# The order of the sixteen matmuls in a half-size product

**Profiler page.** One profiled execution on the slowest core, in us unless ns is written; L12 is line 12 of the kernel. 1 busy time (PEld: TensorE's weight loads), 2 busy tenths in 40 slices (PEclk: granted clock), 3 DMA queues, 4 the chain that ended last, 5 costly groups with the idle time before them and its releaser, 6 DMA issues.

```text
span 4933.0 us, 93340 instructions; the slowest of 8 cores (4922.2 to 4933.0 us)
## 1 busy us (share of the span) xinstructions
PE 4748.8 (96%) x37442; PEld 3622.0 (73%) x37442; DVE 2680.0 (54%) x4270; ACT 1025.6 (21%) x2123; POOL 1134.8 (23%) x1143
## 2 busy tenths in 40 slices
PE   4999999999999999999999999999999999999997
PEld 2777877778665877868687777877666658788785
DVE  5654545461546845727565454547444467457376
ACT  3110101156245100101420110104101351001013
POOL 0422323220000422404152232323000004224040
PEclk8999999999999999999999999999999999999999
DMA  5476766653331444434456666764444224444435
GB/s 125 82 130 112 137 114 132 121 93 69 86 87 27 86 78 86 86 72 90 76 109 112 122 126 115 138 111 77 83 78 98 74 36 85 78 86 86 83 70 114
DMA packets 98888, 465.02 MB, mean 94 GB/s; under 512 B 8992, under 2 KB 27680, under 8 KB 62624
## 3 DMA queue, kind: packets, MB, share of 16 engines
q0 software_dynamic: 69392, 402.71, 45.6%
q1 hardware_dynamic: 29072, 56.34, 3.4%
HBM read 836.53 MB, written 25.18 MB: 175 GB/s over the span
## 4 chain that ended last, share of the span: by engine, by line
PE 83%; DMA 8%; DVE 3%; issue 2%; ACT 2%; POOL 1%; SPq 0%; DVEq 0%; POOLq 0%; ACTq 0%
PE ps L569 24%; PE ps L505 17%; PE ps L507 17%; PE ps L406 10%; DMA pool_sb<-w 6%; PE ps L615 5%; PE ps L687 2%; PE ps L631 2%; PE ps L704 2%; PE ps L460 1%; DMA pool_sb<-wo 1%; PE ps L475 1%; PE ps L470 1%; DMA pool_sb<-wqT 1%; POOL pool_sb L1507 0%
## 5 line engine op out<-in xcount | busy, mean ns | idle before, releaser
L505 PE MATMUL ps<-h_sb,pool_sb 128*128 128x257 bf16 x5440 | 1230.7, 273 | 21.6 <-DVE pool_sb L1163 8.6
L569 PE MATMUL ps<-pool_sb 128*128 128x384 bf16 (+1 forms) x8448 | 1230.2, 308 | 16.2 <-POOL pool_sb L1553 12.7
L507 PE MATMUL ps<-h_sb,pool_sb 128*128 128x256 bf16 x5440 | 1230.9, 274 | 0.0
L569 PEld LDWEIGHTS ps<-pool_sb 128*128 128x128 bf16 x8448 | 822.1, 97 | 421.4 <-issue 20.1
L505 PE MATMUL ps<-pool_sb 128*128 128x257 bf16 x4080 | 935.0, 274 | 22.7 <-DVE t_sb L1236 22.0
L507 PE MATMUL ps<-pool_sb 128*128 128x256 bf16 x4080 | 934.8, 273 | 0.0
L1036 DVE SCALAR_TENSOR_TENSOR x_sb<-ps,x_sb 128x384 f32<-128x384 f32 (+1 forms) x768 | 388.0, 512 | 651.9 <-PE ps L569 651.4
L505 PEld LDWEIGHTS ps<-h_sb,pool_sb 128*128 128x128 bf16 x5440 | 535.1, 98 | 98.7 <-issue 24.1
L406 PE MATMUL ps<-h_sb,pool_sb 128*128 128x384 bf16 (+1 forms) x3648 | 546.2, 311 | 60.2 <-DVE h_sb L1096 48.1
L1507 POOL DMA_DIRECT2D pool_sb<-w x304 | 169.9, 560 | 1798.4 <-PE ps L569 934.4
L507 PEld LDWEIGHTS ps<-h_sb,pool_sb 128*128 128x128 bf16 x5440 | 524.3, 96 | 77.9
(11 more groups left out here) (155 smaller groups left out, 4489.8 us busy)
## 6 DMA issues: line engine op xcount, KB each, us to landing
pool_sb<-w POOLq DMA_DIRECT2D x208, 1024.0 KB, 8.5
pool_sb<-w POOLq DMA_DIRECT2D x64, 576.0 KB, 6.6
pool_sb<-wk POOLq DMA_DIRECT2D x16, 1024.0 KB, 9.5
pool_sb<-wqT POOLq DMA_DIRECT2D x16, 1024.0 KB, 9.4
pool_sb<-wv POOLq DMA_DIRECT2D x16, 1024.0 KB, 9.6
pool_sb<-wo POOLq DMA_DIRECT2D x16, 1024.0 KB, 10.2
pool_sb<-conv_cv POOLq DMA_DIRECT2D x16, 1024.0 KB, 13.5
pool_sb<-w POOLq DMA_DIRECT2D x16, 768.0 KB, 7.3
```

Source lines behind the costliest of these rows:

```text
L505: e.matmul(PS[:, 2 * p, 0:HW], lhs[:, kc, :], rhs[:, kc, 0:HW], start=start and kc == 0, stop=stop and kc == 7, skip_group_check=True)
L507: i = e.matmul(PS[:, 2 * p + 1, 0:HW - 1], lhs[:, kc, :], rhs[:, kc, HW:HT], start=start and kc == 0, stop=stop and kc == 7, skip_group_ch ...
L569: i = e.matmul(out[:, :n], W[:, hc, d % 2 * 128:d % 2 * 128 + 128], HID[:, hc, t0:t0 + n], start=hc == 0, stop=hc == size - 1)
```

**Timings so far.**

| what | value |
|---|---|
| time, median of 3 runs | 4939.7 us (4936.83 to 5392.84) |
| time of the profiled execution | 4934.51 us |
| its span, slowest core | 4933.0 us (cores 4922.2 to 4933.0) |
| PE busy | 4748.8 us, 96% of the span |
| weight loads (PEld) | 3622.0 us, 73%, 37442 loads for 37442 matmuls |
| DVE, ACT, POOL busy | 2680.0, 1025.6, 1134.8 us |
| matmuls of line 505, of line 507 | 9520, 9520 (5440 with h_sb and 4080 without, each) |
| mean granted clock of the cores | 0.990 to 0.992 |
| chain that ended last | PE 83%, DMA 8%, DVE 3% |

**Computes.**

```python
def swiglu(h, w13, w2):
    gate, up = jnp.split(h @ w13, 2, axis=-1)      # (B, S, D_FF) each
    return (jax.nn.silu(gate) * up) @ w2

for i in range(DEPTH):
    x = x + 0.5 * swiglu(rmsnorm(x, ffn1_norm[i]), ffn1_w13[i], ffn1_w2[i])
    ...
    x = x + 0.5 * swiglu(rmsnorm(x, ffn2_norm[i]), ffn2_w13[i], ffn2_w2[i])
```

**Patch.** Inside one product the two loops change places. Before, each of the eight weight tiles is used for the first token half and then for the second; after, all eight are used for the first half and then all eight again for the second. The operands, the number of instructions and the order of the sums in each bank are the same.

```diff
         def product(p, lhs, rhs, start, stop, event):
 
-            for kc in range(8):
-                e.matmul(PS[:, 2 * p, 0:HW], lhs[:, kc, :], rhs[:, kc, 0:HW], start=start and kc == 0, stop=stop and kc == 7,
-                         skip_group_check=True)
-                i = e.matmul(PS[:, 2 * p + 1, 0:HW - 1], lhs[:, kc, :], rhs[:, kc, HW:HT], start=start and kc == 0,
-                             stop=stop and kc == 7, skip_group_check=True)
+            for half, n in ((0, HW), (1, HW - 1)):
+                for kc in range(8):
+                    i = e.matmul(PS[:, 2 * p + half, 0:n], lhs[:, kc, :], rhs[:, kc, half * HW:half * HW + n],
+                                 start=start and kc == 0, stop=stop and kc == 7, skip_group_check=True)
             i.then_inc(mm.sem, mm.up(*event))
```

**Predicted.** The prediction took TensorE as the bound where the change acts; 4939.7 us less 3 us, a tenth of a possible 30 us from shorter matmul steps, gave about 4937 us, range 4900 to 4962 us.

**After the run.** New time over old: 0.9958, so close to no change.

The changed kernel is a little faster: the ratio of its time to that of the kernel before is 0.9958, with a 95% interval of 0.9939 to 0.9976. Of 4939.7 us that is about 21 us less (12 to 30), near 4919 us. The medians of all 18 executions of each, 4958.89 us after and 4969.57 us before, hold executions in which one half of the chip ran at a lower clock; the ratio leaves those out. The profiled execution took 4920.02 us, the spans of its cores 4904.3 to 4918.5 us, at granted clocks of 0.990 to 0.992, as before.

A forecast was written before the change was run, and what follows sets the result against it.

The forecast's parts named there:

- The bound: In the products of lines 505 and 507, TensorE itself was said to be the bound: 2166 us, 44% of the span.
- Holding a weight tile for two matmuls brings nothing: In the products, a weight load already stands hidden before every matmul, so changing weights each time loses nothing: 0 us.
- The prediction's way to a slower kernel: In the products, new weights draw more power, clock falls from 1.00 to 0.96: 90 us, 5030 us; slower by over 2%: 0.06.
- The size of the step: In the products, 110.7 ns a step against line 460's 109.1: 30 us over 19040 matmuls, a tenth counted, 3 us.
- VectorE, ScalarE and the transfers see the same times: Around the products, sums into each bank, waits and the end signal stay put, so these see no change.

**Why the prediction was right, and what it mis-sized.**

**The main cause.** The kernel is faster by a ratio of 0.9958 (0.9939 to 0.9976), because the token tiles of a product no longer follow each other end to start. Three of the seven products read summed tokens, four the original ones. With the order of the token tiles changed alone, weights and banks left as before, the ratio was 0.9963 (0.9948 to 0.9979) and the mean step inside the products the same as with the whole change: 110.1 ns against 110.7 (products on the original tokens) and 112.4 (on the summed tokens). In matmuls run by themselves a step costs 2.3 ns more (111.5 against 109.2) when a token tile begins in the 16 bytes in which the one before ended. Rows of 513 elements, read as 257 and then 256, do that 14 times in each product on the summed tokens, and 8 or 6 times in one on the original tokens, where only the two halves of a row touch. With the rows' bases on multiples of 16 bytes that is 3 x 14 + 2 x 8 + 2 x 6 = 70 times in a chunk, 11900 in 170 chunks, at 2.3 ns an estimated 27 us. The traces of the kernel before bear the count out step by step: in the products on the second half of the original tokens the two halves of the fourth row meet at a multiple of 16 bytes, and the step that follows takes 108.4 and 109.0 ns, where the steps after touching pairs take 111.7 to 113.4 (means over all cores). Reading all first halves and then all second ones leaves gaps of half a row and more, and no such case. The estimate fits the summed tokens better than the original ones: 16.4 us against 17.7 us that their steps gave, and 10.9 us against 6.4. Single steps of the changed kernel, too, reach up to 113.3 ns with no tile beginning where the last ended, so the addresses of two neighbouring tiles have a further effect, whose rule stays open.

The Trainium skill, "SBUF — State Buffer", section "Specifications (TRN2)", gives SBUF lines of 16 bytes, asks for at least two hits in a line for full bandwidth, and says that each cross to a new line pays a penalty. The traces agree with the 16 bytes. They don't show that penalty in a tile that is read without gaps, eight elements to a line: one of 256 elements at a multiple of 16 bytes takes 109.2 ns, and what costs here is to begin in the line in which the last tile ended.

**The bound: right.** The prediction took TensorE as the bound and the step of one matmul as what is left to change. PE busy fell by 23.1 us (4748.8 to 4725.7), and the chain that ended last kept its shares (PE 83%, DMA 8%).

**Holding a weight tile for two matmuls brings nothing: right.** With only the weights changed to a new tile for every matmul, the steps stayed at 110.7 and 112.4 ns. The prediction's way to a slower kernel, new weights that draw more power and a granted clock of 0.96 in the products, did not come: the mean granted clock of the cores stayed at 0.990 to 0.992. No run measured the power. The Trainium skill, "SBUF — State Buffer", section "Who interferes with whom", counts two independent read ports for TensorE, one for the moving operand and one for weight loads. The traces agree as far as they go: no choice of weight tile changed a step.

**The size of the step: the failed term.** The prediction compared 110.7 ns in the products with 109.1 ns in the 256-column matmuls on the memory tokens (line 460), 30 us over 19040 matmuls, and then counted a tenth of it, 3 us. About 21 us (12 to 30) came in the time. Three things were wrong in that step. The sample of 110.7 ns was taken from a product on the original tokens; those on the summed tokens, 8160 of the 19040 matmuls, ran at 112.4. The page before had the hint: 1230.7 us for 10880 matmuls are 113.1 ns each, 935.0 us for 8160 are 114.6. The difference was looked for in banks and weights, neither of which moves a step. And the addresses of the token tiles, named only as a reason to discount the 30 us, were the main cause of it: with the summed tokens read from multiples of 16 bytes, and the order untouched, their step was 109.1 ns, an estimated 0.4 ns of the fall being a column left out of every second matmul. The range of 4900 to 4962 us took in the result because it was wide enough for all of the 30 us; the sum behind 4937 us did not have the mechanism.

**VectorE, ScalarE and the transfers see the same times: nearly.** VectorE was busy for 2680.0 us before and 2679.5 after, ScalarE for 1025.6 and 1024.8. The waits are not quite the same. Over the eight cores of the two profiled executions, the distances between neighbouring matmuls inside and between products, waits left out, add up to 25.3 us less (17.7 in the products on the summed tokens, 6.4 in the others, 1.2 between products). The time from the first matmul to the last fell by 16.4 us only (4883.0 to 4866.6). The distances over 150 ns from a product's last matmul to whatever matmul comes next grew from 72.5 to 79.9 us, and the rest by some 2 us. A part of that stands in the waits of the slowest core for the weights of the cross-attention's work on the memory tokens, which is done between products (line waited for: us, times, longest us). The kernel before:

```profile
PE ps L470 <- DMA pool_sb<-wqT: 4.8, 4, 1.7
PE ps L475 <- DMA pool_sb<-wo: 3.1, 6, 1.2
...
PE ps L460 <- DMA pool_sb<-wv: 0.9, 3, 0.4
PE ps L460 <- DMA pool_sb<-wk: 0.8, 2, 0.5
```

The kernel after:

```profile
PE ps L475 <- DMA pool_sb<-wo: 6.7, 6, 2.2
PE ps L470 <- DMA pool_sb<-wqT: 3.6, 3, 2.1
PE ps L460 <- DMA pool_sb<-wk: 3.6, 2, 2.1
...
PE ps L460 <- DMA pool_sb<-wv: 1.3, 2, 0.9
```

Together 9.6 us before and 15.2 us after; as a mean over the eight cores 7.6 and 10.5 us. That the products come to an end sooner and the transfers don't land sooner would explain it, and is not shown. From core to core the 72.5 and 79.9 us spread by some 5 us (standard deviation), so how the giving back divides stays open, and its size is not clear of the noise: the 25.3 us of the steps lie within the 12 to 30 us of the time. With the summed tokens at multiples of 16 bytes it was about 19 us in the time (12 to 26) for 25 us in the steps.

**What to carry to other kernels.**

Where TensorE is busy 96% of the time, read the distance between two starts, not the length of a matmul, and do it for each kind of operand apart: a mean hides that one kind costs 1.7 ns more. Give the rows of a moving operand a length that is a multiple of 16 bytes and cut them at such multiples, or read the pieces in an order in which none begins in the 16 bytes where the last one ended. Holding a weight tile for two matmuls or changing it each time, and alternating two banks or staying in one for eight matmuls, made no difference here and is free to follow other needs. Of a gain on the bounding engine a part can come back as waits on transfers.

**What the runs showed of the hardware.**

- The distance between two matmuls that wait for nothing was 109.2 ns for 256 columns at the full clock, in one bank or two, with held or new weights. The Trainium skill, "TensorE: Matmul & The Clock Gate", section "Back-to-back issue gap", gives N / 2.4 + 2.5 ns at the full clock for an isolated matmul, for 256 columns an estimated 109.2 ns. The traces agree with the figure, here in streams of 192 and 320 matmuls.
- A start that is not on a multiple of 16 bytes cost 0.8 ns by itself at element 1 (110.0 against 109.2 ns), and nothing on average at elements 2 and 4. A 257th column cost 0.8 ns as well (110.0 ns at multiples of 16 bytes).
- A token tile that begins in the 16 bytes in which the last one ended cost another 2.3 ns (112.3 against 110.0 ns from element 1, 111.5 against 109.2 from elements 2 and 4), seen in the step of the tile that begins there, that is, in the start of the tile after it.
